# Low part of the normed query and key blocks: subtracted on GpSimd in place of VectorE

## The edit

`low_part` moves from VectorE's list to GpSimd's, with the waits that it had. On GpSimd it stands between the low parts of the weights: at step m first `make_low` for tile n+2, when block m is the first of tile n, then `low_part` of block m-3. Before, `make_low` ran through all tiles with nothing between. VectorE's loop ends one step sooner. Nothing else is changed: buffers, the other engines' lists and the queue of DMAs are the same.

```diff
--- before.py
+++ after.py
@@ -524,8 +524,21 @@
 
         @block.gpsimd
         def _(pool_e):
-            for n in range(1, len(QK_TILES)):
-                make_low(pool_e, n)
+            def low_part(m):
+                w = blocks[m][3]
+                pool_e.wait_ge(hi_ready, m + 1)
+                if m >= 2:
+                    pool_e.wait_ge(stored[m % 2], 32 * (m // 2))
+                pool_e.tensor_tensor(qk_lo[m % 2][:, 0:w], qk[m % 2][:, 0:w], qk_hi[m % 2][:, 0:w].bitcast(F32),
+                                     ALU.subtract).then_inc(lo_ready, 1)
+
+            make_low(pool_e, 1)
+            for m in range(len(blocks)):
+                n = blocks[m][0]
+                if m == first[n] and n + 2 < len(QK_TILES):
+                    make_low(pool_e, n + 2)
+                if 3 <= m < count + 3:
+                    low_part(m - 3)
             pool_e.wait_ge(acc_ready, count)
             ahead["low"](pool_e)
 
@@ -598,21 +611,11 @@
                 dve.scalar_tensor_tensor(r[:, 0:w], acc[m % n_acc][:, 0:w], const["gains"][:, W_OF[n]:W_OF[n] + 1], r[:, 0:w],
                                          ALU.mult, ALU.mult).then_inc(bank_done, 1)
 
-            def low_part(m):
-                w = blocks[m][3]
-                dve.wait_ge(hi_ready, m + 1)
-                if m >= 2:
-                    dve.wait_ge(stored[m % 2], 32 * (m // 2))
-                dve.tensor_tensor(qk_lo[m % 2][:, 0:w], qk[m % 2][:, 0:w], qk_hi[m % 2][:, 0:w].bitcast(F32),
-                                  ALU.subtract).then_inc(lo_ready, 1)
-
-            for m in range(count + 3):
+            for m in range(count + 2):
                 if m < count:
                     split_squares(m)
-                if 2 <= m < count + 2:
+                if m >= 2:
                     normal(m - 2)
-                if m >= 3:
-                    low_part(m - 3)
 
         @block.tensor
         def _(pe):
```

## What the kernel has to compute

```python
h = rms_norm(x, norm_g[l])
p = jnp.einsum('btd,dc->btc', h, w_in[l])
(qa, ka, va, za, qb, kb, vb, zb, qc, kc, vc, zc, ga, gb, gc) = jnp.split(p, SPLIT_POINTS, axis=-1)
...
qa = rms_norm(qa.reshape(B, T, H_A, 2, HEAD_DIM), qk_gain_a[l, 0])   # and ka, qb, kb, qc, kc
oa = diff_attention(qa, ka, va, lam, lam_init, subln_g_a[l])         # ob, oc: the other branches
...
m = jax.nn.sigmoid(ga) * ya + jax.nn.sigmoid(gb) * yb + jax.nn.sigmoid(gc) * yc
x = x + jnp.einsum('btd,de->bte', m, w_out[l])
```

## Where the time went without the edit

| | us |
|---|---|
| time before, median of 2 runs | 958.91 (958.0 to 959.82) |
| profiled execution, its own time | 961.48 |
| its span, slowest core (core 0) | 959.7 |
| spans of cores 1 to 7 | 948.4, 946.1, 942.2, 954.1, 948.4, 948.9, 943.2 |
| TensorE matmuls busy in the span | 846.5 (88%) |
| VectorE busy | 554.1 (58%) |
| ScalarE busy | 412.9 (43%) |
| GpSimd busy | 258.1 (27%) |

### Its profile

How to read it: one execution, slowest core, us unless ns; L and a number is a source line. 1 busy time by engine, 2 the same in 40 slices (tenths; PEclk the granted TensorE clock), 3 DMA queues, 4 the chain that set the end, 5 groups by cost and what they waited for, 6 DMA issues and landing times. The chain is left out here.

```text
span 959.7 us, 14606 instructions; the slowest of 8 cores (942.2 to 959.7 us)
## 1 busy us (share of the span) xinstructions
PE 846.5 (88%) x5458; PEld 815.8 (85%) x5458; DVE 554.1 (58%) x996; ACT 412.9 (43%) x798; POOL 258.1 (27%) x126
## 2 busy tenths in 40 slices
PE   1899995699999998899679999978997999899986
PEld 1899995699999888789658888877887999799986
DVE  2676210012898898998386666407792555574641
ACT  4564100103444444434265566524553665775330
POOL 1010200211311202212164444221001322356761
PEclk9999998699999999998899999998899999999998
DMA  6563319322434334355895735149854722234453
GB/s 167 154 183 100 98 42 41 87 82 66 124 108 144 123 108 142 110 157 187 227 271 125 187 78 151 42 125 258 215 146 114 194 67 68 72 94 120 132 170 115
DMA packets 79084, 124.62 MB, mean 130 GB/s; under 512 B 14503, under 2 KB 59175, under 8 KB 77607
## 3 DMA queue, kind: packets, MB, share of 16 engines
q1 hardware_dynamic: 75703, 111.63, 44.6%
q10 hardware_dynamic: 3312, 12.06, 4.1%
HBM read 98.05 MB, written 25.61 MB: 129 GB/s over the span
## 5 line engine op out<-in xcount | busy, mean ns | idle before, releaser
L954 POOL TENSOR_TENSOR keep_turns<-keep_x,keep_turns 128x1024 fp32r<-128x1024 f32 (+1 forms) x43 | 89.7, 2088 | 185.3 <-ACT keep_turns L947 185.3
L596 DVE RECIPROCAL qk_qk<-qk_qk 128x384 f32<-128x384 f32 (+3 forms) x47 | 113.6, 2416 | 21.8 <-ACT qk_qk L553 21.8
L318 DVE COPY val_v_out<-val_acc 128x256 f32<-128x256 f32 (+1 forms) x51 | 20.8, 409 | 108.1 <-PE val_acc L400 77.7
L445 POOL TENSOR_TENSOR early_lo<-keep_x,early_hi 128x1024 fp32r<-128x1024 f32 x17 | 40.6, 2390 | 149.0 <-ACT early_hi L441 149.0
L634 PE MATMUL qk_acc<-keep_turns,early_hi 128*128 128x416 f32 (+1 forms) x176 | 60.7, 345 | 11.6 <-DVE qk_qk L598 6.9
L553 ACT ACTIVATE qk_qk<-qk_side,keep_eps 128x384 f32<-128x384 f32 (+3 forms) x47 | 26.4, 562 | 98.4 <-DVE qk_qk_lo L606 95.6
L745 POOL TENSOR_TENSOR aa_prob<-aa_prob,aa_stat 128x2048 f32<-128x2048 f32 x12 | 43.2, 3602 | 78.9 <-DVE aa_stat L796 78.9
L635 PE MATMUL qk_acc<-early_kv_lo,early_hi 128*128 128x416 f32 (+1 forms) x176 | 59.9, 340 | 0.0
L636 PE MATMUL qk_acc<-keep_turns,early_lo 128*128 128x416 f32 (+1 forms) x176 | 59.8, 340 | 0.0
L887 PE MATMUL aa_o_ps<-aa_turned,aa_v 128*128 128x128 f32 x384 | 53.1, 285 | 4.8 <-ACT keep_o_a L819 4.8
L398 PE MATMUL val_acc<-early_hi,keep_turns 128*128 128x256 f32 x136 | 39.8, 293 | 19.6 <-POOL early_lo L286 19.6
(11 more groups left out here) (219 smaller groups left out, 2646.6 us busy)
## 6 DMA issues: line engine op xcount, KB each, us to landing
keep_x<-in_w_qk SPq DMA_DIRECT2D x25, 512.0 KB, 4.5
keep_turns<-q SPq DMA_DIRECT2D x96, 96.0 KB, 6.2
keep_turns<-k_a SPq DMA_DIRECT2D x16, 512.0 KB, 7.6
keep_x<-in_w_mrg ACTq DMA_DIRECT2D x15, 512.0 KB, 3.7
grid_raw<-rpb_pad SPq DMA_DIRECT2D x48, 160.0 KB, 4.8
keep_x<-in_x SPq DMA_DIRECT2D x12, 512.0 KB, 4.1
keep_x<-in_w_mrg SPq DMA_DIRECT2D x12, 512.0 KB, 4.3
v_a<-val_v_out SPq DMA_DIRECT2D x32, 128.0 KB, 2.9
```

The lines of the kernel that those rows point to most:

```text
L445: pool_e.tensor_tensor(w_lo[n % n_w], w_raw[n % 2], w_hi[n % n_w].bitcast(F32), ALU.subtract).then_inc(w_low, 1)
L596: dve.reciprocal(r[:, 0:w], r[:, 0:w]).then_inc(inv_ready, 1)
L954: pool_e.tensor_tensor(w_lo[j % n][:, 0:ks, :], raw[j % n][:, 0:ks, :], w_hi[j % n][:, 0:ks, :].bitcast(F32), ALU.subtract).then_inc(w_low, 1)
```

## Timing with the edit

The edit saved 2.4% of the run time.

| | before | changed |
|---|---|---|
| median of the runs, us | 955.88 (10 runs, 951.43 to 960.14) | 931.25 (11 runs, 928.19 to 941.74) |
| ratio, 95% interval | | 0.9756 (0.9716 to 0.9796) |
| profiled execution, span of core 0 | 959.7 | 929.5 |

The changed kernel is faster by 2.4%: 955.9 x 0.0244 = 23.3 us. 935 had been forecast from a median of 958.9; more runs of the kernel before brought that to 955.9, and the changed one is at 931.3. The forecast gain was 23.8 us.

A forecast was written before the change was run, and what follows sets the result against it. VectorE was taken to set the stage's pace, its low parts held by GpSimd's subtractions. 22.3 us in the stage plus 1.5 at its end, 23.8, off the 958.9 median gave 935; range 929 to 947.

The forecast's parts named there:

- part 1: VectorE in the queries and keys stage: 45.5 us come off, 204.4 to 158.9, and TensorE becomes the slower one.
- part 2: TensorE alone in the stage: floor 221.9 us against 247.9, at most 26.0 to be won, 22.3 taken.
- part 3: GpSimd's blocks' low parts: 1.01 us for 384 columns, 45 us in all, slack 2.4 us, little at `q` pairs.
- VectorE under 160 us busy: Sign expected in the changed profile of the stage: VectorE's busy time below 160 us, from 204.4.
- a `qk_sq_lo` well over 0.6: Sign of being wrong: VectorE's low part of the squares taking well over 0.6 us in the changed profile.
- The rival's holding: GpSimd's subtractions hold VectorE's low part of the squares, 1.0 us each: 6 us won, 953; chance 0.09.
- what would show it: Signs in the changed profile: TensorE's windows some 225 us, its multiplication wait near zero, the root waiting for TensorE's sums.
- part 4: End of the stage: the next stage's load is issued 5.65 us before TensorE's end, not 4.1; 1.5 us won.
- The sum: Whole program: 22.3 us in the stage plus 1.5 at its end, 23.8 us won.
- The slower one: Rival: VectorE's reciprocals hold GpSimd's low parts to 3.6 us; stage 272 us, 24 us slower, 983; chance 0.06.
- 103 + 47 L: Stage time in us if root, high part and GpSimd's low part of L us bound it; passes 247.9 at L = 3.1.
- Half of it comes: Rival: late weights stop TensorE 1 us at 8 or more places, half clock returns; about 14 won, 945; chance 0.13.

The follow-up runs named there:

- before_unread: Kernel before, GpSimd writing zeros in place of the weights' low parts and reading nothing; stage 226.8 us against 246.6, two whole programs 936.0 and 940.8 us.
- dve_one: Changed kernel plus one VectorE multiplication per block with one PSUM and one SBUF input, result unused; stage 223.4 us, program 0.9819 of before.
- weights_behind: Changed kernel with GpSimd's two jobs of a step swapped, block's low part ahead of the weights'; stage 230.6 us against 223.2.
- pool_twice: Changed kernel with each block's low part computed twice on GpSimd before it is handed over; stage 230.5 us, program 0.9862 of before.
- all_on_dve: Kernel before with the 24 low parts of weight tiles moved from GpSimd to VectorE; stage 237.1 us, program 0.9914 of before.
- dve_two_b: Changed kernel plus one VectorE subtraction of two SBUF tiles per block, result unused, second run; stage 224.8 us against 223.2.

## Review

### Why the prediction was right, and where it was not

- **The bound** (part 1). Right: VectorE had the pace and TensorE takes it over. That the low parts' held time tips it was in the prediction, but its share was left open there, since the change takes work and holding off together. It is the larger one: in `before_unread`, with the work left in place and the holding gone, 19.8 of the 23.4 us are won, and `dve_one` puts 24 us of work back (47 instructions, most of 540 ns) without a loss. Shape by shape the work was 24.7 of the 45.5 us and the holding 20.8; the 26 and 19 of the prediction took every low part for one of 384 columns.
- **TensorE's floor** (part 2). 221.9 us by the starts of blocks; measured 222.7 on core 0 and 223.2 in the mean. Of the 3.7 us that I took off the gain (one stretch at 1.2 GHz, late weights, odd ends) only about 1 was lost: no stretch but the first came, and on core 0 no weights were late. That term was too large by some 3 us.
- **GpSimd's price** (part 3). 1.01, 1.08, 0.73 and 0.46 us were read off two shapes; 1.04, 1.08, 0.74 and 0.46 were measured. The turn came as reckoned: weights ready at 281.75 - 277.42 = 4.3 after the block's end (4.6), low part at 5.4 (5.6). The reciprocals stayed at 2.55 and 2.75. The 384 columns are 1044 ns in the mean and not 1017, their median, since a few were held by VectorE for up to 0.2 us.
- **Missed in part 1**: VectorE under 160 us busy. It is 169.6. Most of the miss is in the subtraction 204.4 - 45.5 = 158.9: rows of neighbours overlap, and VectorE's busy time before without the rows of L606 is 166.2. The rest is holding, and with it came one of the signs that the prediction had named for being wrong, a `qk_sq_lo` well over 0.6. The rival's holding does occur, in the k_b and k_c blocks, where VectorE's turn and TensorE's drift apart; timeline of the changed kernel:

```profile
368.80 2.39 POOL L445 TENSOR_TENSOR early_lo<-keep_x,early_hi 128x1024 fp32r<-128x1024 f32 x1
369.29 2.19 DVE L603 TENSOR_TENSOR qk_sq_lo<-keep_z_early,qk_sq_hi 128x256 fp32r<-128x256 f32 x1
...
371.16 1.19 POOL L532 TENSOR_TENSOR qk_qk_lo<-qk_qk,qk_qk_hi 128x384 fp32r<-128x384 f32 x1
```

A low part of the squares of 256 columns is held from 369.29 to 371.48; the eight of that shape have a mean of 1081 ns, in place of some 420; three of them were held, and one of the two of 128 columns. It is the same holding as in the earlier trace rows, on the other subtraction. In these blocks VectorE has spare time, and TensorE is not reached.
- **Missed in what would show it**: I expected the root to wait for TensorE's sums. It waits for next to nothing; ScalarE's squares, first in its turn, do the waiting (84.5 us), and the late weight loads, for which 1 to 2 us in several places were reckoned, cost ScalarE 1.1 us once.
- **The end of the stage** (part 4). 1.5 us were forecast; 3.3 came on core 0, and 0.7 in the mean over the cores. On core 0 the issue came 5.0 us ahead of TensorE's end, 0.9 earlier than before and not 1.5; the rest is that the load took 4.9 us to land rather than 7.3. Core 0's pause before was longer than that of a typical core (8.2 us against 5.9).
- **The sum.** 23.8 us forecast; on core 0, from whose rows it was made, 25.2 + 3.3 = 28.5 were won in this stage and its pause, so the sum was too small there by 4.7. Over the eight cores it is 24.1, and the program's ratio says 23.3. That forecast and ratio agree to half a microsecond is partly chance: the terms taken off in part 2 were too large, and core 0 before stood above the mean of the cores.
- **The rivals.** The slower one had the right price: 103 + 47 L at L = 4.2 is 300, measured 296.9 (the sum's parts were off, as said above). It did not come since GpSimd is not held by a reciprocal: 2.39 us beside one of 2.75. "Half of it comes" needs late weights; `weights_behind` shows that they are one low part away, and `pool_twice` that a stretch at 1.2 GHz can follow such a wait (six of eight cores).

### What to carry to other kernels

Where two engines' subtractions hold each other, look for instructions of one group with the same shape and very different durations: a mean far above the median can be time that another engine's work costs, as here 968 ns over some 550. Moving one of the two was worth the holding, though the other engine needs 1.9 times as long for it, because the ring through that engine had slack; work that ring out before, with the order in which the engine does its jobs and the stores that free its buffers. And when the next bound is near, its floor (starts of products, times their number) tells the gain better than the time taken off the old one.

### What the runs showed of the hardware that was not expected

- GpSimd's subtraction costs 455 ns for 128 columns, 739 for 256, 1083 for 416, 2397 for 1024 (changed kernel); VectorE's 286, 415, 582 and 1219 where nothing held it (`all_on_dve`). GpSimd is 1.6 to 2.0 times slower.
- A GpSimd memset of 128x1024 (954 ns) holds no subtraction on VectorE: 549 and 582 ns throughout.
- The holding goes both ways: beside the extra subtractions of `dve_two_b` GpSimd's of 128x1024 took 2591 ns in the mean, in place of 2397.
- Putting 29 us of weight subtractions (24 x 1.22) on a near-full VectorE, and so ending the holding, made the stage 9.5 us shorter.
